# One hybrid layer on one core: the mLSTM log-weight row broadcast once per head, the key sum as a 257th column

### Which function is being tuned?

```python
def step(carry, inp):                       # one chunk, all heads
    C, n, m = carry
    b = jnp.cumsum(fc, axis=1)
    logw = b[..., :, None] - b[..., None, :] + ic[..., None, :]
    logw = jnp.where(causal, logw, NEG_INF)
    ...
    w_intra = jnp.exp(logw - m_t[..., None])
    s = jnp.einsum('blhd,bshd->bhls', qc, kc) * w_intra
    num = jnp.einsum('bhls,bshd->bhld', s, vc) + w_inter * jnp.einsum('bhvk,blhk->bhlv', C, qc)
    den = jnp.sum(s, axis=-1) + w_inter * jnp.einsum('bhk,blhk->bhl', n, qc)
    ...
    C_new = decay * C + jnp.einsum('bhs,bshv,bshk->bhvk', w_end, vc, kc)
    n_new = decay * n + jnp.einsum('bhs,bshk->bhk', w_end, kc)
```

### What does the change do?

The masked log-weight row is no longer made per chunk. Once per head two matmuls with a selector of the head broadcast the whole row of 1024 tokens into two PSUM banks, and VectorE adds the mask on the way into an SBUF tile `A_m`; in each chunk ScalarE's exponential reads a slice of it, and waits for the staging of the chunk instead of for the log-weight matmul. The two key-sum matmuls with one column are gone; the two update matmuls take 257 columns, the second into another bank, and VectorE updates the state in two operations of 257 columns. The mask is float32 now. The scratch of GpSimd's dynamic DMA is set to 8192.

```diff
+                pe.wait_ge(s_slab_split, n0 + 8)
+                h_group(sl[7], 0, t0 + 7)
+                pe.wait_ge(s_kT_taken, 4 * h + 4)
+                pe.wait_ge(s_dqk_taken, h + 1)
+                for i, b in enumerate((b_W, b_N)):
+                    last = pe.matmul(b[:, :], head_sel[:, :], A_row[:, 512 * i:512 * (i + 1)], start=True, stop=True)
+                last.then_inc(s_A_ready, 1)
+                for g in (1, 2):
+                    h_group(sl[7], g, t0 + 7)
-                h_unit(n0 + 7, sl[7], t0 + 7)
                 with pe.Fori(0, NC // 2) as c2:
...
                         last.then_inc(s_scores_ready, 1)
-                        pe.matmul(b_W[:, 0:L], ident_b[:, :], mask_b[:, :], start=True, stop=False)
-                        pe.matmul(b_W[:, 0:L], ones[0:4, :], A_pick[:, :], start=False, stop=True).then_inc(s_logw_ready, 1)
                         pe.wait_ge(s_slab_split, n + 1)
                         h_group(slot, 0, t)
                         pe.wait_ge(s_weighted_ready, i1)
...
                         pe.matmul(b_N[:, 0:257], SW[:, :], vc, start=True, stop=True)
-                        for k in range(2):
-                            pe.matmul(b_N[:, 260 + k:261 + k], kw[:, k * P:(k + 1) * P], ones[:, 0:1], start=True, stop=True)
...
                         for k in range(2):
-                            last = pe.matmul(b_U[:, k * 256:(k + 1) * 256], kw[:, k * P:(k + 1) * P],
-                                             v_all[:, bass.ds(c, 1), 0:256].rearrange("p a n -> p (a n)"), start=True, stop=True)
+                            last = pe.matmul((b_U, b_W)[k][:, 0:257], kw[:, k * P:(k + 1) * P], vc, start=True, stop=True)
...
-                    act.wait_ge(s_logw_ready, i1)
-                    act.activation(SW[:, :], b_W[:, 0:L], ACT.Exp, bias=col[:, B_:B_ + 1]).then_inc(s_weights_ready, 1)
+                    act.wait_ge(s_staged, i1)
+                    act.activation(SW[:, :], A_m[:, bass.ds(c, 1), :].rearrange("p c l -> p (c l)"), ACT.Exp, bias=col[:, B_:B_ + 1])\
+                       .then_inc(s_weights_ready, 1)
...
+                dve.tensor_scalar(head_sel[:, :], ones[0:4, :], ident[0:4, bass.ds(h, 1)], None, ALU.mult)
...
+                dve.wait_ge(s_A_ready, h1)
+                for i, b in enumerate((b_W, b_N)):
+                    dve.tensor_tensor(A_m[:, 4 * i:4 * i + 4, :], b[:, :].rearrange("p (c l) -> p c l", c=4),
+                                      mask[:, :].rearrange("p (c l) -> p c l", c=1).to_broadcast([P, 4, L]), ALU.add)
...
-                    dve.tensor_scalar(A_pick[:, :], A_row[:, cc], ident[0:4, bass.ds(h, 1)], None, ALU.mult)
...
-                    stt(Cn[:, :, 0:256], Cn[:, :, 0:256], col[:, 4:5], b_U[:, :].rearrange("p (k n) -> p k n", k=2),
-                        ALU.mult, ALU.add)
-                    stt(Cn[:, :, 256], Cn[:, :, 256], col[:, 4:5], b_N[:, 260:262], ALU.mult, ALU.add).then_inc(s_C_new, 1)
+                    for k in range(2):
+                        last = stt(Cn[:, k, :], Cn[:, k, :], col[:, 4:5], (b_U, b_W)[k][:, 0:257], ALU.mult, ALU.add)
+                    last.then_inc(s_C_new, 1)
```

More of the change, by code:

```diff
@@ L142, in hybrid_layer @@
         ident = sb("ident", [P, P])
-        ident_b = sb("ident_b", [P, P], BF16)
-        mask_b = sb("mask_b", [P, P], BF16)
+        mask = sb("mask", [P, P])
+        A_m = sb("A_m", [P, NC, L])
         ones = sb("ones", [P, P])
@@ L147, in hybrid_layer @@
         A_row = sb("A_row", [4, N])
-        A_pick = sb("A_pick", [4, L])
+        head_sel = sb("head_sel", [4, P])
         cols = sb("cols", [P, NC + 1, 4, 4])
@@ L208, in hybrid_layer @@
         s_scores_ready = sem("scores_ready")
-        s_logw_ready = sem("logw_ready")
+        s_A_ready = sem("A_ready")
         s_weights_ready = sem("weights_ready")
@@ L456, in _ @@
         def _(pool):
-            for tile_, value in ((ident, 0.0), (ident_b, 0.0), (mask_b, 0.0), (ones, 1.0), (eps, EPS)):
+            for tile_, value in ((ident, 0.0), (mask, 0.0), (ones, 1.0), (eps, EPS)):
                 pool.memset(tile_[:, :], value).then_inc(s_consts, 1)
[L459 to L464, removed]
+            pool.wait_ge(s_consts, 4)
+            pool.affine_select(out=ident[:, :], in_=ident[:, :], compare_op=ALU.not_equal, fill=1.0, base=0,
+                               pattern=[[-1, P]], channel_multiplier=1).then_inc(s_masks, 1)
+            pool.affine_select(out=mask[:, :], in_=mask[:, :], compare_op=ALU.is_ge, fill=MASKED, base=0,
                                pattern=[[1, P]], channel_multiplier=-1).then_inc(s_masks, 1)
@@ L604, in h_unit @@
                     h_group(slot, g, t)
-            pe.wait_ge(s_consts, 5)
-            pe.wait_ge(s_masks, 3)
+            pe.wait_ge(s_consts, 4)
+            pe.wait_ge(s_masks, 2)
             for g in range(NG):
@@ L904, in take @@
                 act.activation(out, bank[g + 3 * second][:, 0:G], func, scale=scale).then_inc(s_group_free[g], 1)
-            act.wait_ge(s_consts, 5)
+            act.wait_ge(s_consts, 4)
             def x_squares(g, ks):
@@ L1183, in _ @@
             dve.wait_ge(s_const_loaded, 48)
-            dve.wait_ge(s_masks, 4)
+            dve.wait_ge(s_masks, 3)
             for g in range(NG):
@@ L1660 @@
     from concourse.bass_utils import run_bass_kernel_spmd
-    nc = bacc.Bacc("TRN2", target_bir_lowering=False, num_devices=1)
+    nc = bacc.Bacc("TRN2", target_bir_lowering=False, num_devices=1, dynamic_dma_scratch_size=8192)
     arrays, args = {}, []
```

### Where does the old version spend its time?

How to read it: one execution, slowest core, us unless ns; L and a number is a source line. 1 busy time by engine, 2 the same in 40 slices (tenths; PEclk the granted TensorE clock), 3 DMA queues, 4 the chain that set the end, 5 groups by cost and what they waited for, 6 DMA issues and landing times.

```text
span 2186.1 us, 32789 instructions
## 1 busy us (share of the span) xinstructions
PE 2065.8 (94%) x12821; PEld 2006.9 (92%) x12821; DVE 965.5 (44%) x1884; ACT 458.5 (21%) x880; POOL 801.9 (37%) x407
## 2 busy tenths in 40 slices
PE   5799999999999999999899989599999999999996
PEld 3799999999999999999889889399999999999995
DVE  6602552055403551155666741974334343443426
ACT  4411220122012220122046422431101010110101
POOL 4553323323333233332522233754334343343433
PEclk8899999999999999999889999799999999999998
DMA  3221331123211331123645331121111111111132
GB/s 136 68 81 60 111 125 64 39 102 115 97 39 64 125 125 40 49 102 125 223 133 162 97 128 47 58 78 43 45 49 50 48 39 50 49 49 44 44 116 78
DMA packets 64142, 180.16 MB, mean 82 GB/s; under 512 B 6648, under 2 KB 22264, under 8 KB 63400
## 3 DMA queue, kind: packets, MB, share of 16 engines
q1 hardware_dynamic: 57664, 154.46, 20.9%
q10 hardware_dynamic: 6376, 24.14, 2.8%
HBM read 141.83 MB, written 36.75 MB: 82 GB/s over the span
## 4 chain that ended last, share of the span: by engine, by line
PE 85%; DVE 9%; issue 2%; ACT 2%; DMA 1%; POOL 1%; SPq 0%; DVEq 0%; ACTq 0%; POOLq 0%
PE bank L581 77%; DVE acc L1178 2%; PE bank L705 1%; PE bank L708 1%; DVE x_in L1178 1%; PE bank L693 1%; PE bank L664 1%; PE bank L701 1%; PE bank L696 1%; DMA x_in<-xT 1%; PE bank L703 0%; PE bank L778 0%; PE bank L838 0%; PE bank L801 0%; PE bank L745 0%
## 5 line engine op out<-in xcount | busy, mean ns | idle before, releaser
L581 PE MATMUL bank<-h_hi,w_hi 128*128 128x344 f32 x2520 | 823.5, 327 | 29.1 <-DVE h_lo L1193 14.5
L581 PE MATMUL bank<-h_lo,w_hi 128*128 128x344 f32 x2520 | 807.6, 320 | 0.0
L581 PE MATMUL bank<-h_hi,w_lo 128*128 128x344 f32 x2520 | 805.8, 320 | 0.4 <-issue 0.4
L478 POOL TENSOR_TENSOR w_hi<-w_raw,ones 128x1024 fp32r<-128x1024 f32 x152 | 288.8, 1900 | 1193.1 <-PE bank L581 1180.4
L581 PEld LDWEIGHTS bank<-h_hi,w_hi 128*128 128x128 f32 x2520 | 475.8, 189 | 36.8 <-DVE h_lo L1193 15.0
L581 PEld LDWEIGHTS bank<-h_hi,w_lo 128*128 128x128 f32 x2520 | 475.4, 189 | 2.3 <-issue 1.0
L581 PEld LDWEIGHTS bank<-h_lo,w_hi 128*128 128x128 f32 x2520 | 475.7, 189 | 0.0
L480 POOL TENSOR_TENSOR w_lo<-w_raw,w_hi 128x1024 fp32r<-128x1024 f32 x152 | 371.6, 2445 | 11.9
L581 PE MATMUL bank<-f_hi,w_hi 128*128 128x344 f32 x768 | 246.4, 321 | 0.0
L581 PE MATMUL bank<-f_hi,w_lo 128*128 128x344 f32 x768 | 245.4, 320 | 0.0
L581 PE MATMUL bank<-f_lo,w_hi 128*128 128x344 f32 x768 | 245.2, 319 | 0.0
(11 more groups left out here) (293 smaller groups left out, 2442.2 us busy)
## 6 DMA issues: line engine op xcount, KB each, us to landing
w_raw<-w_stream SPq DMA_DIRECT2D x161, 512.0 KB, 3.3
d_side<-side_t ACTq DMA_DIRECT2D x32, 516.0 KB, 2.7
gates<-d_side SPq DMA_DIRECT2D x24, 344.0 KB, 4.2
dC<-stC SPq DMA_DIRECT2D x32, 256.0 KB, 3.4
qkb<-d_qk SPq DMA_DIRECT2D x32, 256.0 KB, 4.0
o_C_s<-dC SPq DMA_DIRECT2D x32, 256.0 KB, 2.0
x_in<-xT SPq DMA_DIRECT2D x3, 1376.0 KB, 11.2
gates<-d_side SPq DMA_DIRECT2D x8, 516.0 KB, 4.0
```

What stands on the lines that cost most here:

```text
L478: pool.tensor_tensor(w_hi[:, slot, :], w_raw[:, slot, :], ones[:, 0:1].to_broadcast([P, 1024]), ALU.mult).then_inc(s_hi_made, 1)
L581: last = pe.matmul(out, st, mv, start=i == 0, stop=i == n - 1)
```

### How long did it take before?

| what | value |
|---|---|
| time, median of 3 runs (lowest, highest) | 2194.12 us (2193.63, 2194.25) |
| span of the profiled execution, first to last instruction | 2186.1 us |
| busy: TensorE matmul, weight load | 94%, 92% of the span |
| busy: VectorE, ScalarE, GpSimd | 44%, 21%, 37% |
| mean granted TensorE clock | 0.973 |
| chain that ended last, TensorE's share | 85% |

### Did it help?

New time over old: 0.9896, so faster.

| | before | changed |
|---|---|---|
| time, median of 4 runs | 2193.88 us | 2169.61 us |
| lowest, highest | 2188.38, 2194.25 | 2167.95, 2171.05 |
| ratio to before, 95% interval | | 0.9896 (0.9883 to 0.9910) |
| profiled execution, its own time | | 2168.67 us |
| span of the profiled execution | 2186.1 us | 2166.9 us |

What follows compares the result with a forecast made beforehand. The prediction took TensorE to bound the chunk loops: 29 us removed less 7 us added gives 22 us, up to 28 us with the operand-size effect. It took 24 us, so 2170 us, between 2163 and 2179 us.

Steps and rivals of the forecast that it cites:

- What bounds the kernel: Chunk loops: TensorE, busy all the time from 700 to 800 us, so what leaves its queue comes off the end.
- The rival: Follow-up experiments, chunk loops: shorter ScalarE and VectorE chain gives the gain; log-weight part alone near 2172 us; no chance given.
- The size of the removal: TensorE's queue per chunk: mask and log-weight matmuls 0.56 us, key sums 0.36 us; 29 us over 32 chunks.
- the change of operand size: Behind each of the two removed entries: up to 0.2 us a chunk more, 6 us in all, an estimate.
- the effect on the neighbours: In the forecast, the operand-size change behind removed matmuls: up to 0.2 us a chunk, 6 us in all.
- The size of the addition: Once per head on TensorE: two broadcasts of 512 columns, 1.75 us a head, 7 us for four heads.
- the price taken from a row on all 128 partitions: Per-head broadcast, priced from the 257-column value product's 0.44 us: 0.88 us for one, 1.75 us for two.
- The sum: Whole kernel: 29 less 7 is 22 us, up to 28 us with the operand-size effect; 24 us taken.
- The deadlines: Weighted scores in each chunk: ready before TensorE asks for them, slack shrinking from 1.3 to some 0.7 us.
- The two VectorE passes: Per head, over the broadcast banks: they come while TensorE does groups 1 and 2 and should be hidden.
- The feared late exponential: ScalarE's exponential behind the staging, 1.8 us later per chunk: TensorE stalls 35 us, 2205 us; slower by over 0.2%: 0.03.

### Why was the prediction right, and where two of its terms were not?

**What bounds the kernel.** The prediction said that TensorE alone bounds the chunk loops, so that what leaves its queue comes off the end. That held and is the main cause of the result: the entries that left TensorE's queue shortened the chunk period from 15.26 to 14.14 us on average, 35.8 us over 32 chunks, with TensorE busy 100 of 100 us in the middle of the loops on either side. Each part done alone took out its own entries and what they cost their neighbours: with the log-weights made once per head and the key sums left per chunk the period was 14.57 us and the kernel took 2180.6 us; with the key sum alone moved it was 14.80 us and 2176.7 us, against 2192.0 us. The rival, that the gain comes from the shorter chain through ScalarE and VectorE, falls with the second: no step from the scores to the weighted scores got shorter there. The scratch size of GpSimd's DMA, also part of the change, was not tried by itself; the time saved up to the end of the heads is accounted for to about 1 us without it.

**The size of the removal.** It was put at 29 us from the starts of the removed entries, with up to 6 us more for the change of operand size. The measured 35.8 us are the upper end. The prediction took the middle and so was some 5 us short. The term that was put too small is the effect on the neighbours, which the prediction had as an estimate with no row behind it. The entries around a removed one have to be counted: the scores' slot fell from 0.45 to 0.36 us when no mask matmul followed it, the product with the carried state from 0.95 to 0.87 us when no one-column matmul preceded it, and the first unit matmul's lead over the second from 0.27 to 0.24 us.

**The size of the addition.** It was put at 7 us, 1.75 us a head. With all 128 partitions of the array in use the two broadcasts do cost 1.72 us a head. With 4 partitions, as the change makes them, they cost 2.12 us, 8.5 us in all, and in two of four heads TensorE's clock falls to 1.2 GHz for 3.4 us behind them, 1.5 us each. The step that failed here is the price taken from a row on all 128 partitions: it missed 0.4 us a head for the change of height and 3.1 us for the clock, and nothing in the prediction looked at the clock behind the new matmuls. The addition was 11.5 us instead of 7. A row of the kernel before hinted at the first: the log-weight matmul that went was on 4 partitions too, and took 0.41 us to the next entry (766.03 - 765.62) for two records of 128 columns, where the scores' four records of 128 columns take 0.36 us in the changed kernel.

**The sum.** The two errors, some 5 us too little removed and 4.5 us too little added, have opposite signs: 35.8 - 11.5 is 24 us, and the prediction had 24 us. The measured medians are 24.3 us apart. That the number came out this close is luck; the cause of the gain was right, and either error alone would have moved it by 5 us.

**The clock.** That the broadcast on 4 partitions makes it fall is shown, by one traced execution of each variant: padded with zeros to 128 partitions, with the same columns and the same place in the queue, it left the clock at 1.00 in all four heads, and the kernel took 2162.4 us; made twice at 4 partitions, the clock fell in three heads of four and the kernel took 2179.9 us. With the broadcast on 4 partitions it fell in the first head in four traces of four. The Trainium skill, TensorE: Matmul & The Clock Gate, section "HAM oscillation — how this bites in real kernels", tells of the clock falling where TensorE stands idle for data; in this trace it fell with the engine's records 100% busy, so a busy engine in the profile is not enough to keep it up. Which heads are hit changed between two executions of the same program; why those, was not tried.

**The deadlines.** They held, with less to spare than said: the weighted scores are ready 0.49 us ahead of their use instead of the estimated 0.7 us (1.29 us before). Between the scores and the value product 0.68 us left TensorE's queue, not 0.56, and the weighted scores come 0.12 us later behind the scores, with ScalarE's exponential still tied to its copy of the last group. The two VectorE passes, 1.29 us, are hidden as said. The feared late exponential did not come.

**What the two first traces seem to say and do not.** Their spans differ by 19.2 us only, since the part behind the heads took 1137.3 us in the one and 1143.3 us in the other. Second traces of both kernels took 1140.9 and 1140.6 us there.

### What carries over to other kernels?

Where TensorE is never idle, price a removed matmul by the distance between the neighbours that stay, up to the second matmul behind it, and not by its own slot: here the neighbours gave 0.2 us a chunk on top of 0.92 us. Price a matmul on few partitions apart from one on all: look at the entry behind it and at the granted clock of the next microseconds. A broadcast that contracts over 4 partitions can be padded with zeros to 128; that took another 4.4 us off the stage of the four heads here. And compare stages, not only spans: two executions of one kernel differed by 6.6 us in one stage of about 75 us.

### What did the runs show of the hardware?

- Two float32 matmuls of 512 columns each cost 2.12 us on 4 partitions, between neighbours on 128, and 1.72 us on 128 partitions; a second pair on 4 partitions behind the first added 1.72 us. So about 0.4 us goes to the change from 128 to 4 partitions and back.
- TensorE's granted clock fell from 2.4 to 1.2 GHz behind 1.9 us of 4-partition matmuls in two of four places in each of three traces, with no idle time of the engine before it; at 3.6 us of them in three of four; behind the same columns on 128 partitions, 1.7 us, in none. Behind the 0.4 us of them that the kernel before has in every chunk it never fell.
- Two float32 matmuls of one column, four records, took 0.36 us to the next entry, 0.09 us a record, and the four records behind them took 0.08 us more than without them.
